# Hybrid SSD and latent-attention layer: ScalarE's root, table load and norm moved within the SSD groups

## What was changed

On ScalarE the root of group g-1 moves from in front of group g's first z block to behind the second. A one-column exponential, whose result nobody reads, is put behind the second gate of every group but the last; it goes into a new last column of `gbias`. The sample's decay exponential of group g+1 moves from behind the second attention half to in front of it, and the copy `norm_high` moves from in front of that half to behind it. On VectorE the norm of group g-1 (`normed`) moves from in front of group g+1's decay differences to behind them and behind the second attention half's split. The low part of the attention's third round moves, in group 0, from in front of the second z block's split to behind `start_state`.

```diff
-        gbias = after("gbias", [P, 2 * KB])
+        gbias = after("gbias", [P, 2 * KB + 1])
...
+            def exp_table():
+
+                act.activation(gbias[:, 2 * KB:2 * KB + 1], v1(V_EPS), ACT.Exp)
+
...
             for g in range(GROUPS):
                 ahead(("z", 2 * g))
                 decays(g)
-                if g:
-                    root(g - 1)
                 if g == 0:
                     conv_out_block(CB - 1)
                 z_block(g, 0)
                 ahead(("z", 2 * g + 1))
                 z_block(g, 1)
+                if g:
+                    root(g - 1)
                 ahead(("gs", g))
                 gate(("gs", g), tz[:, g, :], g)
                 if g == 0:
                     o_high(3)
                 ahead(("gm", g))
                 gate(("gm", g), tm[:, g % 2, :], KB + g)
+                if g + 1 < GROUPS:
+                    exp_table()
                 if g:
                     ahead(("m", g - 1, 0))
                 squares(g)
-                if g:
-                    norm_high(g - 1)
+                if g + 1 < GROUPS:
+                    sample_decays(g + 1)
                 if g:
                     ahead(("m", g - 1, 1))
-                if g + 1 < GROUPS:
-                    sample_decays(g + 1)
+                    norm_high(g - 1)
...
-                if g == 0:
-                    o_low(2)
                 ahead(("z", 2 * g + 1))
...
-                if g == 1:
-                    o_low(3)
+                if g < 2:
+                    o_low(2 + g)
...
                 if g:
                     ahead(("m", g - 1, 0))
-                if g:
-                    normed(g - 1)
                 if g + 1 < GROUPS:
                     decay_log(g + 1)
                 if g:
                     ahead(("m", g - 1, 1))
-                if g:
+                    normed(g - 1)
                     norm_low(g - 1)
```

More of the change, by code:

```diff
@@ L1377, in _ @@
             dve.tensor_copy(ones_r[:], ones)
-            dve.tensor_scalar(gbias[:], v1(V_GATE, 2 * KB), 0.5, None, ALU.mult).then_inc(setup_done, 1)
+            dve.tensor_scalar(gbias[:, 0:2 * KB], v1(V_GATE, 2 * KB), 0.5, None, ALU.mult).then_inc(setup_done, 1)
             ahead(("c", 1))
```

## The computation

```python
seg = jnp.where(causal, acum[:, :, None] - acum[:, None, :], -jnp.inf)   # decay differences
y = jnp.einsum('bijg,bijgr,bjgrp->bigrp', cb, jnp.exp(seg).astype(dtype), xdt)
...
yg = (yh.reshape(bsz, L, D_INNER) * jax.nn.silu(z)).reshape(bsz, L, SSM_GROUPS, D_INNER // SSM_GROUPS)
yg = _rmsnorm(yg).reshape(bsz, L, D_INNER) * lp['ssm_norm_g']            # root of a mean of squares
...
mix = (g_ssm * y_ssm + g_mla * y_mla) @ lp['w_out']                      # sigmoid gates, here by tanh
```

## The kernel as it stood

| what | value |
|---|---|
| median of 3 runs | 827.81 us (825.86 to 827.83) |
| profiled execution, its span | 827.16 us, 825.0 us |
| TensorE (PE) busy | 797.6 us, 97% of the span |
| VectorE (DVE) busy | 590.5 us, 72% |
| ScalarE (ACT) busy | 478.5 us, 58% |
| the SSD stretch, 312 to 530 us | PE busy 211.3 of 218.0, DVE 188.9, ACT 128.7 |
| PE idle in 312 to 345, 345 to 375, 375 to 405 us | 2.4, 3.4, 0.2 us |
| one SSD group in the steady part (low part of L1292 from 375.22 to 477.87 us, 4 groups) | 25.66 us |
| third round's low part in group 0 (DVE L1479) | 323.90 us, lasts 1.61 us |
| the high part that VectorE's next split waits for there (ACT L900) | 323.99 us, lasts 1.04 us |

### One profiled run, no edit

How to read it: one execution, slowest core, us unless ns; L and a number is a source line. 1 busy time by engine, 2 the same in 40 slices (tenths; PEclk the granted TensorE clock), 3 DMA queues, 4 the chain that set the end, 5 groups by cost and what they waited for, 6 DMA issues and landing times.

```text
span 825.0 us, 15682 instructions
## 1 busy us (share of the span) xinstructions
PE 797.6 (97%) x6347; PEld 767.2 (93%) x6347; DVE 590.5 (72%) x974; ACT 478.5 (58%) x828; POOL 84.9 (10%) x174
## 2 busy tenths in 40 slices
PE   5999999999999999999999999999999999999994
PEld 5998999899899898888999999999999999999993
DVE  5796956746745758798888988666688887755554
ACT  5694855755656568544666546434457887633432
POOL 0214111111102002000000000000000000001212
PEclk9999999999999999999999999999999999999997
DMA  8457335335336225343443444555555554555541
GB/s 300 141 184 284 113 127 163 111 107 175 104 102 183 78 92 160 114 124 123 151 145 126 147 136 133 201 176 160 172 155 155 168 163 162 170 154 175 159 127 58
DMA packets 34088, 123.32 MB, mean 149 GB/s; under 512 B 4192, under 2 KB 4336, under 8 KB 33760
## 3 DMA queue, kind: packets, MB, share of 16 engines
q1 hardware_dynamic: 30816, 110.67, 42.6%
q0 software_dynamic: 3008, 10.98, 3.8%
q10 hardware_dynamic: 192, 0.66, 0.2%
HBM read 118.26 MB, written 4.04 MB: 148 GB/s over the span
## 4 chain that ended last, share of the span: by engine, by line
PE 72%; DVE 14%; ACT 9%; issue 3%; DMA 1%; ACTq 0%; DVEq 0%
PE ps_acc L427 13%; PE ps_acc L428 12%; PE ps_acc L429 12%; DVE wlo L1292 3%; PE ps_row L428 3%; PE ps_row L429 3%; PE ps_row L427 3%; ACT whi L900 2%; PE ps_cb L428 2%; PE ps_tr L428 2%; PE ps_tr L429 2%; PE ps_cb L429 2%; PE ps_tr L427 2%; PE ps_cb L427 2%; DVE seg L1579 2%
## 5 line engine op out<-in xcount | busy, mean ns | idle before, releaser
L1292 DVE TENSOR_TENSOR wlo<-wraw,whi 128x1024 fp32r<-128x1024 f32 x204 | 248.9, 1222 | 165.3 <-ACT whi L900 165.0
L900 ACT CAST whi<-wraw 128x1024 fp32r<-128x1024 f32 x204 | 213.3, 1046 | 123.9 <-DMA wraw<-in_wst 123.3
L427 PE MATMUL ps_acc<-xh,whi 128*128 128x288 f32 x576 | 177.0, 307 | 10.1 <-DVE wlo L1292 8.4
L428 PE MATMUL ps_acc<-xl,whi 128*128 128x288 f32 x576 | 171.0, 297 | 0.0
L429 PE MATMUL ps_acc<-xh,wlo 128*128 128x288 f32 x576 | 170.8, 297 | 0.0
L427 PEld LDWEIGHTS ps_acc<-xh,whi 128*128 128x128 f32 x576 | 109.4, 190 | 18.2 <-DVE wlo L1292 8.4
L428 PEld LDWEIGHTS ps_acc<-xl,whi 128*128 128x128 f32 x576 | 109.5, 190 | 0.5
L429 PEld LDWEIGHTS ps_acc<-xh,wlo 128*128 128x128 f32 x576 | 109.4, 190 | 0.0
L1351 DVE SCALAR_TENSOR_TENSOR cv<-xp,vec,cv 128x292 f32<-128x292 f32 x96 | 50.1, 522 | 7.9 <-ACT cv L965 5.5
L427 PE MATMUL ps_acc<-o_h,whi 128*128 128x288 f32 x128 | 39.4, 308 | 0.0
L428 PE MATMUL ps_acc<-o_l,whi 128*128 128x288 f32 x128 | 37.7, 295 | 0.0
(11 more groups left out here) (444 smaller groups left out, 2250.8 us busy)
## 6 DMA issues: line engine op xcount, KB each, us to landing
wraw<-in_wst SPq DMA_DIRECT2D x204, 512.0 KB, 3.5
side<-in_ukT POOLq DMA_DIRECT2D x8, 256.0 KB, 3.7
side_v<-in_ukT POOLq DMA_DIRECT2D x8, 256.0 KB, 3.4
out_ssm<-s_out POOLq DMA_DIRECT2D x8, 256.0 KB, 2.6
x<-in_xT SPq DMA_DIRECT2D x2, 576.0 KB, 4.8
ax<-in_xT POOLq DMA_DIRECT2D x1, 1152.0 KB, 6.0
out_y<-d SPq DMA_DIRECT2D x4, 288.0 KB, 2.1
ckvT<-in_cacheT POOLq DMA_DIRECT2D x1, 1024.0 KB, 7.1
```

The lines of the kernel that those rows point to most:

```text
L427: pe.matmul(out, w, mh, start=first, stop=False)
L428: pe.matmul(out, w, ml, start=False, stop=False)
L900: act.copy(whi[:, s % RING, :], wraw[:, s % RING, :]).then_inc(split_hi, 1)
L1292: tt(wlo[:, s % RING, :], wraw[:, s % RING, :], whi[:, s % RING, :].bitcast(F32), ALU.subtract).then_inc(split_lo, 1)
```

## Measured

Slower: a run takes 0.51% more time than it did.

The changed kernel took 831.48 us (median of 6 runs, 829.79 to 831.90) against 827.33 us (825.86 to 827.83) for the kernel before: ratio 1.0051, 95% interval 1.0040 to 1.0062. It is slower by half a per cent. The profiled execution took 831.23 us, its span is 829.4 us.

A forecast was written before the change was run, and what follows sets the result against it. The prediction took a loop through VectorE and ScalarE to pace the groups: 2.2 us won in the first groups, 1.3 us lost over five or six steady ones, about 0.9 us faster, 826.9 us (824.5 to 829.2).

The forecast's parts named there:

- What bounds the groups: SSD groups: a loop through VectorE and ScalarE sets the pace, though TensorE is busy 97% of the time.
- The gain in groups 0 and 1: TensorE's holes in the first groups: root's 1.8 us shorten group 1's, the low part gives 0.4; together 2.2 us won.
- The third round's low part: Group 0: moving it gives only 0.4 us of the 1.61 us hole, as the next high part ends no earlier.
- The norm itself was in the loop and stays.: VectorE's norm in the steady groups' loop: moving it adds nothing to the loop by itself.
- The forecast for a steady group: Loop of VectorE and ScalarE: 2.4 us taken away, 2.7 us added, 0.2 to 0.3 us longer per group.
- The terms that the forecast took away: Steady loop: root with table load, 1.28 + 0.50 us, and VectorE's 0.61 us wait for the sample's exponential; 2.4 us.
- those that it added: Steady loop: a split (1.2 us), the norm's copy (0.6 us), the high part behind it (about 1 us); 2.7 us.
- The way to the other side: Norm's copy holds exponential, split and accumulator's release by 0.7 us instead of 0.25 in each of six groups: about 830.0 us.
- A slower kernel: Whole kernel: slower by over 0.3%, chance 0.08.
- The forecast's loop: Decay differences, exponential, z block, split, products, transposed tokens, gating, then decay differences again, through VectorE and ScalarE.

## Review

### Why the prediction was wrong

Forecast was a gain of 0.9 us (826.9 us, 824.5 to 829.2); the kernel became 4.15 us slower (831.48 against 827.33 us).

**The main cause: the norm moved behind the decay differences.** On VectorE the norm of group g-1 now comes behind the decay differences and one more split. ScalarE's copy of that norm stands in its program ahead of the next high part and of the next group's exponential, so ScalarE stands 4.33 us and starts the exponential at 476.84 us though its input was ready at 473.16. A steady group takes 26.76 us instead of 25.66. With only the norm put back on VectorE the same kernel took 822.19 us and 25.36 us per group (with the copy put back as well 822.67 us and the same period); with the norm moved alone in the kernel before (and the sample's exponential ahead of its copy) it took 842.85 us and 28.45 us per group. With the norm left late but the copy moved behind the exponential, and its low part behind the first gate's split, it took 821.75 us. So neither the root, nor the table load, nor the norm's place on VectorE by itself costs the time; the two in-order waits behind the late norm do, the copy's on ScalarE and the low part's on VectorE. The copy's is enough by itself: with the gating freed from the low part the group still took 26.77 us. Whether the low part's would be was not measured.

**What bounds the groups: right.** The prediction took the pace from a loop through VectorE and ScalarE and not from TensorE, although TensorE was 97% busy. The profile bears it out: freed of that loop TensorE needs 25.36 us per group, 0.30 less than before.

**The gain in groups 0 and 1: right.** 2.2 us were forecast, 2.03 measured (32.40 to 30.37 us): the holes of 1.61 and 1.71 us at the third transposes shrank to 1.25 and 0.88 us, and one of 0.59 us for the z block went. The third round's low part gave 0.36 of its 1.61 us, as forecast (0.4). In group 0 no other move lies ahead of that third transpose. With root, table load and low part left in their old places and only the norm moved, the stretch took 32.41 us, so the gain is theirs.

**The step that failed: "The norm itself was in the loop and stays."** The forecast for a steady group took away the root with its load and one wait, added a split, ScalarE's copy and a high part, and came to 0.2 to 0.3 us longer. In that sum the norm was counted as 0.9 us that move from one place of the loop to another and cancel. In fact it cost the loop almost nothing where it stood. Before, VectorE's split ended at 466.52 us and TensorE's decay rows at 467.24 (467.02 + 0.22): VectorE would have waited 0.7 us for the rows, and the norm, 466.52 to 467.46, filled that wait; only the 0.14 us from the rows' end to the start of the decay differences (467.38) were left to win. Moved away, the norm leaves the wait (0.66 us in the changed kernel, at 469.77) and costs its full 0.94 us further on. The terms, each from one start to the next (a split's end is counted at the start of what follows it, 1.14 us behind its own):

| from the end of the split before the decay differences to the start of the split before the products | before | changed |
|---|---|---|
| split's end to decay differences: the norm before, a wait for the rows in the changed kernel | 0.86 | 0.74 |
| decay differences, before with the wait for the sample's exponential | 4.01 | 3.42 |
| next split | none | 1.14 |
| norm | none | 0.98 |
| ScalarE's copy of it | none | 0.58 |
| high part, as far as it holds the exponential | 0.15 | 0.95 |
| exponential, before with the root and its load, then silu's load | 4.95 | 3.11 |
| silu and high part, to the split | 1.38 | 1.51 |
| sum, us | 11.35 | 12.43 |

The rest of the loop kept its length (14.31 and 14.33 us), so the sums give 25.66 and 26.76 us. The terms that the forecast took away came as forecast (1.84 us for root and load, 0.59 for the wait; 2.4 forecast), and those that it added came to 1.14 + 0.58 + 0.80 = 2.52 us (2.7 forecast). The norm, which it put at nothing, came to +0.86 us: only 0.12 went in the first line, and 0.98 came further down. With 0.13 us in the last line that is +1.08 us where 0.25 was forecast. (The forecast's own terms, 1.2, 0.6 and about 1 less 2.4, add up to 0.4 and not to 0.2 to 0.3; that slip is the smaller part.) From group 1 to group 7 the loss is 5.46 us where 1.3 was forecast; less the 2.03 us won that is 3.43 us. The rest of the 4.15 us isn't explained by the groups: in the two traces, 1.03 us lie ahead of them, where starts scatter by as much from run to run.

**The way to the other side had been named** (the copy holds exponential, split and accumulator by 0.7 us per group instead of 0.25: 830.0 us, or 829.8 by the forecast's own figures) and was the one that came, with 1.1 us. A slower kernel was given a chance of 0.08, and what makes it 1.1 us and not 0.25, the wait for the decay rows that the norm had filled, was not seen.

**The longest wait in the changed kernel's profile is not the cause.** TensorE's list of waits shows 6.3 us for the accumulator that the attention gating frees. Freeing it earlier took that wait away and left the kernel at 830.97 us, 26.77 us per group: 1.18 us of waiting came back at the third transpose. Two paths of almost the same length lead from the late norm to TensorE, by the gating and by the exponential, z block, split and transposed tokens; cutting one leaves the other.

**Through TensorE the loop closes.** The decay rows come 10.8 us behind the third transpose in both kernels (456.43 to 467.24, 458.93 to 469.73). In the changed kernel VectorE waits for them, so a late third transpose delays the next decay differences and with them everything behind; before, the norm stood in that gap. The forecast's loop ran back through VectorE's gating alone and left this second way out.

### What to carry to other kernels

Before moving an instruction out of a serial loop, look at what its engine would wait for if it weren't there: work that fills a wait costs almost nothing where it is, and can cost its full time at another place of the loop. When an operation moves to a later place, follow every instruction on other engines that waits for it in program order, and move these too: here the same late norm made a kernel of 831.48 or of 821.75 us, by where its copy and low part stood. The largest wait on a bottleneck's list is worth its time only if no second path ends just behind it: here taking 6.3 us of waits away changed the time by 0.5 us, within the scatter of the runs.

### What the runs showed of the hardware that was not expected

In these traces a table load (ACT_TABLE_LOAD, 1283 ns) stands on ScalarE in front of some changes from one function to another. Ahead of the experiments one load more per group was counted on, since the root between silu and tanh calls for the tables to be changed again. It didn't come so: these are ScalarE's table loads from 308 to 530 us in the changed kernel, 25 of them against 24 before (line, count | busy us, mean ns | idle us before them):

```profile
L1153 ACT ACT_TABLE_LOAD x8 | 10.3, 1283 | 0.1
L1136 ACT ACT_TABLE_LOAD x7 | 9.0, 1283 | 0.1
L1140 ACT ACT_TABLE_LOAD x7 | 9.0, 1283 | 0.1
L1124 ACT ACT_TABLE_LOAD x1 | 1.3, 1283 | 0.0
L970 ACT ACT_TABLE_LOAD x1 | 1.3, 1283 | 0.0
L1129 ACT ACT_TABLE_LOAD x1 | 1.3, 1283 | 0.0
```

Before, eight of the loads stood in front of the sample's exponential (L1124), and none in front of a tanh. In the changed kernel, from group 1 on, the exponential behind the second gate (L1129) runs right behind the gate's tanh without a load:

```profile
462.69 0.50 ACT L1140 ACTIVATE tm<-ps_acc,gbias 128x288 f32<-128x288 f32 x1 [1.33 <-PE ps_acc L429]
463.09 0.19 ACT L1129 ACTIVATE gbias<-vec 128x1 f32<-128x1 f32 x1
```

The load for the first gate's tanh (L1140) serves it too; in group 0, where the tanh came behind a silu with no load, it needs one. So the one-column exponential moves a load in group 0 alone; from group 1 on the root's new place has already put that load in front of the first gate's tanh. The Trainium skill, "ScalarE: Activation LUTs", section "Table sets: the hidden batching unit", lists exp and tanh in one set. These rows agree. The same page of the Trainium skill, section "What ACT_TABLE_LOAD costs", gives 1283 ns for a load and about 1380 ns of drain with it. The load takes 1283 ns here too, but no such drain shows: between the end of the exponential (478.33 + 0.31) and the start of the silu (479.95) lie 1.31 us, load included.
